# A hybrid decoder trunk: products of ones on TensorE in four waits, and another order of work at five places

## What was changed

`keep_running` multiplies `ones_r` by itself into a part of PSUM that nobody reads. It is called in the waits of the start, ahead of the second half of the output product, ahead of the first blocks of the second mixer, and in the last head. At the start the last of the eight squares is no longer added by VectorE: TensorE accumulates its four quarters with the folded sum of the other seven, and ScalarE's first `Ln` moves to the front. The other edits change orders: the gate weights of a head are loaded earlier; in head 0 one low part comes ahead of a convolution tile; the rounding of q and k of head 0 comes later among the gate rows, and three more tiles of a block come ahead of the transposed gate columns; in the output product the order of GpSimd's loads and VectorE's `first_tiles` differs; ahead of the second mixer's heads one block's weights are split before the forget-gate rows, and `SUM_AT` is 11.

```diff
--- before.py
+++ after.py
@@ -414,10 +414,16 @@
                 sp.wait_ge(slot_lo, prod(PAIRS - 1, 4) + 1)
                 load_half(1)
 
+            def load_gate_weights(h):
+                sp.dma_start(flat(wg[:, :, :]),
+                             gate_weights[ds(h, 1)].rearrange("a p n -> (a p) n")).then_inc(wg_loaded, 16)
+
             def load_head(h):
                 first = isinstance(h, int) and h == 0
                 if not first:
                     load(h * 2, 0)
+                    sp.wait_ge(wg_lo, h)
+                    load_gate_weights(h)
                     sp.wait_ge(qkv_mm, h * (2 * QT + CT) - CT)
                     if isinstance(h, int) and h == AH - 1:
                         sp.wait_ge(last_stored, 32)
@@ -432,10 +438,8 @@
                 for i in range(2):
                     sp.wait_ge(xm_stored[i], h * 32 + 32)
                 load_x(h, xmr, xm_d, xmr_loaded)
-                if not first:
-                    sp.wait_ge(gate_mm, h * (2 * QT + CT))
-                sp.dma_start(flat(wg[:, :, :]),
-                             gate_weights[ds(h, 1)].rearrange("a p n -> (a p) n")).then_inc(wg_loaded, 16)
+                if first:
+                    load_gate_weights(0)
 
             for i in range(X_PARTS):
                 w = HK // X_PARTS
@@ -742,30 +746,28 @@
                     if u < HK - 3:
                         load_rest(f, u + 2)
                 store_sum(f, HK - 2)
-                stored(f, HK - 2)
+                pool.wait_ge(prod_done, out_prod(f, last, 0) + 1)
                 if f == 0:
-                    pool.wait_ge(prod_done, out_prod(0, last, 0) + 1)
                     load_y(1, 0, 0, 0, Y_FIRST)
-                    load_rest(1, 0)
                 else:
-                    pool.wait_ge(prod_done, out_prod(1, last, 0) + 1)
                     load_h(0, 5)
                 pool.wait_ge(prod_done, out_prod(f, last, 1) + 1)
                 load_rest(f, HK - 1)
-                if f:
-                    pool.wait_ge(stage_loaded, 16 * 12)
-                    pool.wait_ge(prod_done, out_prod(1, last, 3) + 1)
-                    load_h(6, 6)
-                else:
+                if f == 0:
                     pool.wait_ge(prod_done, out_prod(0, last, 2) + 1)
                     load_y(1, 1, 1, 0, Y_FIRST)
                     pool.wait_ge(prod_done, out_prod(0, last, 3) + 1)
                     load_y(1, 1, 0, 0, Y_FIRST)
-                store_sum(f, HK - 1)
-                if f == 0:
                     pool.wait_ge(stage_loaded, 16 * 8)
                     for half, tokens in ((0, 0), (1, 1), (1, 0)):
                         load_y(1, half, tokens, Y_FIRST, HK)
+                    stored(0, HK - 2)
+                    load_rest(1, 0)
+                else:
+                    pool.wait_ge(stage_loaded, 16 * 12)
+                    pool.wait_ge(prod_done, out_prod(1, last, 3) + 1)
+                    load_h(6, 6)
+                store_sum(f, HK - 1)
 
 
             pool.wait_ge(f_row, 7)
@@ -811,7 +813,8 @@
             act.dma_start(bf[:, :], b_b_f.rearrange("a g -> g a")).then_inc(par_loaded, 16)
             act.dma_start(bg[:, :], a_b_gate.rearrange("a g -> g a")).then_inc(par_loaded, 16)
             act.wait_ge(const_ready, 5)
-            act.activation(ones_r[:, :], ones[:, :], ACT.Copy)
+            act.activation(rstd[:, 0:1], ones[:, 0:1], ACT.Ln).then_inc(rstd0_ready, 1)
+            act.activation(ones_r[:, :], ones[:, :], ACT.Copy).then_inc(rstd0_ready, 1)
 
             def round_slot(n, c, i):
 
@@ -841,7 +844,6 @@
                 if k >= 3:
                     act.wait_ge(sum0_ready, k - 2)
                 act.activation(acc0[:, :, :] if k == 0 else sqx[k % 2][:, :, :], x0[:, :, k, :], ACT.Square).then_inc(sq0_ready, 1)
-            act.activation(rstd[:, 0:1], ones[:, 0:1], ACT.Ln).then_inc(rstd0_ready, 1)
             for s in range(3):
                 round_first(s)
             act.wait_ge(sumsq_done, 1)
@@ -976,7 +978,7 @@
                         round_w(h * 2 + 2, 0)
                     if j == 2 * QT + 1 and not (isinstance(h, int) and h == AH - 1):
                         high_xc(h + 1)
-                    if first and j in (2, 4):
+                    if first and j in (2, 5):
                         p = 1 if j == 2 else 0
                         tanh_tile(PAIRS - 1, PAIRS // 2 + 1, p, 2)
                     if j == NJ - 1:
@@ -994,18 +996,19 @@
                 head_a1(h)
             head_a1(AH - 1)
 
+            def round_qk(h):
+                act.wait_ge(qk_loaded, h * 16 + 16)
+                act.activation(flat(qkh[:, :, :]), flat(qk2[:, :, :]), ACT.Copy).then_inc(qk_hi, 1)
+
             def gates():
 
                 act.wait_ge(grow, 3)
                 act.activation(gr["e"][:, :], gr["abs"][:, :], ACT.Exp, scale=-1.0).then_inc(gexp, 1)
                 act.wait_ge(gexp, 1)
                 act.activation(gr["e"][:, :], gr["e"][:, :], ACT.Ln, bias=1.0).then_inc(gexp, 1)
+                round_qk(0)
                 act.wait_ge(grow, 10)
                 act.activation(gr["floor"][:, :], gr["m"][:, :], ACT.Exp, scale=-1.0).then_inc(gexp, 1)
-
-            def round_qk(h):
-                act.wait_ge(qk_loaded, h * 16 + 16)
-                act.activation(flat(qkh[:, :, :]), flat(qk2[:, :, :]), ACT.Copy).then_inc(qk_hi, 1)
 
             def round_v(h):
                 act.wait_ge(v_loaded, h * 32 + 32)
@@ -1085,7 +1088,6 @@
             round_w(A2_0 + 2, 0)
             o_gate(0, 0, 1, ax[1], False)
             round_w(A2_0 + 3, 1)
-            round_qk(0)
             gates()
             o_gate(0, 0, 2, ax[0])
             act.activation(vh[0:MROWS, 0, :], rstd[0:MROWS, 0:DV], ACT.Copy, scale=0.0).then_inc(zeroed, 1)
@@ -1239,11 +1241,11 @@
             inv_sqrt(halves(ax[0]), RT[:, :], 1.0 / D, rtmp[:, :], AH + 2, two, ln_ready, rstd_ready)
 
 
+            round_w(B1_0 + 2, B1_0 % 2)
             act.wait_ge(f_row, 3)
             act.activation(fg["e"][:, :], fg["abs"][:, :], ACT.Exp, scale=-1.0).then_inc(gexp, 1)
             act.wait_ge(gexp, 4)
             act.activation(fg["l1"][:, :], fg["e"][:, :], ACT.Ln, bias=1.0).then_inc(gexp, 1)
-            round_w(B1_0 + 2, B1_0 % 2)
             act.wait_ge(xl_ready, 8 * HK + KT)
             for i in range(2):
                 act.wait_ge(rb_stored[i], 16 * HK)
@@ -1430,12 +1432,12 @@
                 dve.wait_ge(slot_lo, prod(n, i) + 1)
                 dve.tensor_tensor(tw[c % 2][:, :], tw[c % 2][:, :], raw[j], ALU.add).then_inc(t_dve, 1)
 
-            for k in range(1, HK):
+            for k in range(1, HK - 1):
                 dve.wait_ge(sq0_ready, k + 1)
                 if k > 1:
                     dve.wait_ge(sum0_ready, k - 1)
                 dve.tensor_tensor(acc0[:, :, :], acc0[:, :, :], sqx[k % 2][:, :, :], ALU.add).then_inc(sum0_ready, 1)
-            dve.wait_ge(sum0_ready, HK - 1)
+            dve.wait_ge(sum0_ready, HK - 2)
             dve.tensor_tensor(two(rtmp[:, :]), acc0[:, 0:2, :], acc0[:, 2:4, :], ALU.add).then_inc(sum0_ready, 1)
             for s in range(3):
                 low_first(s)
@@ -1478,7 +1480,7 @@
                 low = SQ[:, 4 + (q + 2) % 4, k0:k1, :]
                 dve.tensor_tensor(low, SR[:, (q + 2) % 4, k0:k1, :], SQ[:, q, k0:k1, :].bitcast(F32), ALU.subtract).then_inc(s_lo, 1)
 
-            dve.wait_ge(rstd0_ready, 2)
+            dve.wait_ge(rstd0_ready, 3)
             normed(0)
             for k in range(HK):
                 lows_x(k)
@@ -1667,8 +1669,9 @@
                 low_w(h * 2 + 2, 0)
                 if first:
                     finish_tile(PAIRS - 1, 0, 1, 2)
+                low_qkv(h, 4)
+                if first:
                     taps_tile(PAIRS // 2 + 1, 0, 2, range(TAPS - 1))
-                low_qkv(h, 4)
                 low_qkv(h, 5)
                 if first:
                     finish_tile(PAIRS - 1, 0, 0, 2)
@@ -1708,7 +1711,6 @@
                                      op0=ALU.mult, op1=ALU.max).then_inc(grow, 1)
             dve.memset(gr["one"][:, :], 1.0).then_inc(grow, 1)
             low_w(A2_0 + 3, 1)
-            low_qk(0)
             dve.wait_ge(gexp, 2)
             dve.scalar_tensor_tensor(out=gr["lf"][:, :], in0=gr["f"][:, :], scalar=0.0, in1=gr["e"][:, :],
                                      op0=ALU.min, op1=ALU.subtract).then_inc(grow, 1)
@@ -1720,6 +1722,7 @@
             dve.tensor_tensor_scan(gr["M"][:, :], gr["one"][:, :], gr["a"][:, :], 0.0, ALU.mult, ALU.max).then_inc(grow, 1)
             dve.wait_ge(grow, 8)
             dve.tensor_scalar(gr["negm"][:, :], gr["M"][:, :], -1.0, None, ALU.mult).then_inc(grow, 1)
+            low_qk(0)
             dve.tensor_tensor(gr["m"][:, :], gr["B"][:, :], gr["M"][:, :], ALU.add).then_inc(grow, 1)
 
             dve.wait_ge(a_tr, 1)
@@ -2070,9 +2073,9 @@
                 first_tiles(f, 0)
                 lows_first(f, HK - 1)
                 t_out(f, 0, False)
```

(37 more changed lines are left out.)

## What the kernel has to compute

```python
h = concat([meta_tokens, x])                       # 528 x 2048
h = h + mlstm_mixer(rmsnorm(h, a_norm), ...)       # 8 heads
#   x_m, o_pre, z = split(xn @ w_in, 3);  x_c = silu(conv4(x_m))
#   q, k = x_c @ w_q, x_c @ w_k;  v = x_m @ w_v    # by head
#   gates = q @ gw_q + k @ gw_k + v @ gw_v + b_gate; lf = cumsum(log_sigmoid(.))
#   chunked matrix memory, sigmoid(o_pre), norm by head, silu(z), @ w_out
h = h + fox_mixer(rmsnorm(h, b_norm), ...)         # 16 heads
#   q, k, v, f_pre, z = split(xn @ w_in); q, k normed by head
#   softmax(q k' + c_q - c_k) v, c = cumsum(log_sigmoid(f_pre + b_f)); silu(z), @ w_out
out = rmsnorm(h, final_norm)[16:]
```

## Where the time went without the edit

| quantity | value |
|---|---|
| time, median of 3 | 2948.73 us |
| profiled execution: time, span | 2946.24 us, 2944.3 us |
| mean granted TensorE clock | 0.992 |
| TensorE busy (PE) | 2843.4 us, 97% |
| VectorE busy (DVE) | 1903.6 us, 65% |
| ScalarE busy (ACT) | 1225.4 us, 42% |
| GpSimd busy (POOL) | 225.7 us, 8% |

### Its profile

How to read it: one execution, slowest core, us unless ns; L and a number is a source line. 1 busy time by engine, 2 the same in 40 slices (tenths; PEclk the granted TensorE clock), 3 DMA queues, 4 the chain that set the end, 5 groups by cost and what they waited for, 6 DMA issues and landing times.

```text
span 2944.3 us, 52637 instructions
## 1 busy us (share of the span) xinstructions
PE 2843.4 (97%) x20861; PEld 2702.1 (92%) x20861; DVE 1903.6 (65%) x2587; ACT 1225.4 (42%) x1599; POOL 225.7 (8%) x319
## 2 busy tenths in 40 slices
PE   6999999998999999999999999999999999999997
PEld 6899999998998999999999999899899898998786
DVE  7999999986564566656679889354454454544532
ACT  5444444444553443334343444433333433434322
POOL 0000000000000221122200000000000000000121
PEclk9999999999999999999999999999999999999998
DMA  4344444455554445444535545222222222222322
GB/s 175 132 144 149 140 137 143 151 174 207 211 215 164 148 161 172 138 154 154 173 122 178 176 137 182 98 90 79 75 90 89 78 83 84 75 93 75 131 86 85
DMA packets 87289, 393.51 MB, mean 134 GB/s; under 512 B 10880, under 2 KB 12032, under 8 KB 63008
## 3 DMA queue, kind: packets, MB, share of 16 engines
q1 hardware_dynamic: 60288, 277.98, 26.9%
q0 software_dynamic: 26704, 114.17, 11.4%
q10 hardware_dynamic: 208, 0.14, 0.0%
HBM read 326.35 MB, written 65.90 MB: 133 GB/s over the span
## 4 chain that ended last, share of the span: by engine, by line
PE 41%; DVE 4%; issue 2%; DMA 2%; ACT 1%; ACTq 0%; DVEq 0%; POOL 0%; POOLq 0%
PE mm L2281 31%; PE ax L2477 2%; PE mm L2645 2%; PE ax L2622 2%; PE mm L2622 2%; PE ax L2645 1%; DVE w_lo L1862 1%; DMA x_f<-h_scratch 1%; DVE tw L1922 0%; PE mm L2321 0%; PE ax L2682 0%; PE ax L2735 0%; ACT w_hi L1143 0%; DMA x_f<-y_scratch 0%; DMA w_raw<-in_slots_dram 0%
## 5 line engine op out<-in xcount | busy, mean ns | idle before, releaser
L2281 PE MATMUL mm<-xl,w_hi 128*128 128x264 f32 (+1 forms) x1824 | 504.0, 335 | 7.3 <-DVE w_lo L1375 6.1
L2281 PE MATMUL mm<-xh,w_hi 128*128 128x264 f32 (+1 forms) x1824 | 498.8, 332 | 4.7 <-DVE xl L1387 3.7
L2281 PE MATMUL mm<-xh,w_lo 128*128 128x264 f32 (+1 forms) x1628 | 466.5, 333 | 0.0
L1375 DVE TENSOR_TENSOR w_lo<-w_raw,w_hi 128x2048 fp32r<-128x2048 f32 x133 | 304.5, 2290 | 85.0 <-ACT w_hi L801 85.0
L2330 PE MATMUL mm<-xq,w_hi 128*128 128x264 f32 x2112 | 345.7, 285 | 0.0
L2281 PEld LDWEIGHTS mm<-xh,w_hi 128*128 128x128 f32 x1824 | 306.0, 189 | 40.4 <-DVE xl L1387 3.5
L2281 PEld LDWEIGHTS mm<-xl,w_hi 128*128 128x128 f32 x1824 | 303.6, 189 | 38.6 <-issue 8.1
L801 ACT ACTIVATE w_hi<-w_raw 128x2048 fp32r<-128x2048 f32 x133 | 253.6, 1907 | 125.1 <-PE mm L2281 115.1
L2281 PEld LDWEIGHTS mm<-xh,w_lo 128*128 128x128 f32 x1628 | 276.7, 189 | 30.4
L2330 PEld LDWEIGHTS mm<-xq,w_hi 128*128 128x128 f32 x2112 | 293.6, 189 | 0.5
L2381 PE MATMUL mm<-s,w_hi 128*128 128x264 f32 x1344 | 246.5, 284 | 5.0 <-DVE w_lo L1407 5.0
(11 more groups left out here) (411 smaller groups left out, 6110.1 us busy)
## 6 DMA issues: line engine op xcount, KB each, us to landing
w_raw<-in_weights_dram SPq DMA_DIRECT2D x132, 1024.0 KB, 4.8
w_raw<-in_slots_dram SPq DMA_DIRECT2D x184, 512.0 KB, 3.6
xm_scratch<-pad POOLq DMA_DIRECT2D x32, 264.0 KB, 3.1
xc_whole<-xc_scratch SPq DMA_DIRECT2D x8, 1056.0 KB, 6.9
xm_whole<-xm_scratch SPq DMA_DIRECT2D x8, 1056.0 KB, 4.8
qk_scratch<-qkv POOLq DMA_DIRECT2D x8, 1056.0 KB, 11.7
qk_whole<-qk_scratch POOLq DMA_DIRECT2D x8, 1056.0 KB, 5.2
xc_load<-xc_scratch POOLq DMA_DIRECT2D x32, 264.0 KB, 3.9
```

Of the source, the lines that this page charges most:

```text
L1375: dve.tensor_tensor(w_lo[par_][:, :], w_raw[par_][:, :], w_hi[par_][:, :].bitcast(F32), ALU.subtract).then_inc(w_lo_ready, 1)
L2281: i = pe.matmul(ps[:, at:at + n], w, v[:, t0:t0 + n], start=first and k == 0, stop=last and k == 2)
```

## Expected

TensorE was taken to bound the kernel almost everywhere, busy 2843.4 of 2944.3 us. Start 2.5, joins 8.5 and clock 2.5 us sum to 13.5 us, about 12.7 us after reordered loads: 2936 us, range 2926 to 2944 us.

## Timing with the edit

The kernel now needs 0.93% less time.

The changed kernel took 2920.3 us (median of four runs, 2918.09 to 2922.67) against 2948.0 us for the kernel before in the same comparison: a ratio of 0.9907, 95% interval 0.989 to 0.9924, or 27.7 us faster. The forecast was 2936 us. The profiled execution's span, from its first to its last instruction, fell from 2944.3 to 2917.9 us.

A forecast was written before the change was run, and what follows sets the result against it.

The forecast's parts named there:

- The joins: Gate products, gate columns and output product wait 15.1 us in all; the new orders should take rather more than half: 8.5 us.
- warning that work put back meets a later wait: At the joins, moved work meets a later wait, so only rather more than half of 15.1 us is won.
- The start: Kernel start: fold about 1.3 us earlier, quarters fit beside it, half of VectorE-limited clock gain kept: 2.5 us together.
- strongest way to slower: Products of ones delay real work, quarters cost 4.2 us, reordered splits only move waits: about 2955 us; chance of slower 0.05.
- The clock in the last head: Around the last head, clock 0.90 on average loses 5 us; products of ones in waits save half: 2.5 us.

## Looking back

### Why the prediction was wrong

The forecast was 2936 us with 2926 to 2944 us as range; the change measured 2920.3 us against 2948.0 us. The direction was right, the size less than half of what came: 12.7 us against 27.7 us.

**The main cause.** The new orders of work bring the whole gain. With them alone, the old start and no product of ones, the kernel took 2918.68 us against 2947.45 us, a ratio of 0.9894 (0.9878 to 0.9911), 28.8 us. TensorE's idle time fell from 100.9 to 84.4 us, and the same 20861 products took 2834.4 instead of 2843.4 us. The new start and the products of ones alone gave 2948.79 us, a ratio of 0.9999 (0.9989 to 1.0009).

**The joins, forecast at 8.5 us: the step that failed.** It counted three waits, 15.1 us in all (for `xq` in the output product, for the gate columns, for the split gate weights), and took rather more than half. With the orders alone those three came to 6.0 + 0.3 + 1.3 = 7.6 us, so 7.5 us went: that half was well judged, though nearly all of it at the gates and almost none at `xq`. Two things were left out.

- Other waits of TensorE in the same trace. Low weights ahead of blocks fell from 7.1 to 2.8 us, low weights in the output product from 5.4 + 1.0 to 2.1 us, the low part in the first head from 3.1 to 0.8 us: 10.9 us. The change moves the splits behind all of them, which the diff says outright; their rows stood beside the three. With the 7.5 us that makes 18.4 us, of which 16.5 us came through as less idle time.
- The clock behind a wait. After the first head's waits of 3.1 and 2.7 us the granted clock was 0.84 and 0.83 over 10 us, that is, partly at 1.2 instead of 2.4 GHz; with the waits gone it stayed at 1.00. Over the kernel the same products became 9.0 us shorter, and the clock rows lose 8.5 us less. The Trainium skill, in TensorE: Matmul & The Clock Gate, section "HAM oscillation — how this bites in real kernels", tells of such a mechanism in a loop that waits for DMA: TensorE idles between groups of matmuls, and the next group starts throttled. The trace agrees behind the wait of 3.1 us, where a gate product took 0.42 us at once instead of 0.28 us; behind the wait of 2.7 us the first four still took 0.28 to 0.30 us, and only the next ones were slow.

The forecast's warning that work put back meets a later wait held in one place: the first scores wait 2.3 instead of 0.7 us.

The gain adds up by place: with the orders of the heads and gate rows alone 13.1 us, with those of the output product alone 10.0 us, and 5.5 us in the trace of all orders where one block's weights are now split ahead of the second mixer's forget-gate rows: a wait of 3.8 us gone, and 1.7 us of clock behind it.

**The start, forecast at 2.5 us faster.** This had the wrong sign. The forecast let the four quarters fit beside the fold if the clock was high. But 60 products of ones took 13.03 us, 0.217 us each, ran to 22.3 us, and TensorE takes its work in order: the squares' sum came at 25.68 instead of 20.27 us and the first tiles at 33.86 instead of 29.16 us. Full speed of the first tiles gave back half of that; 2.3 us were lost by the third part of PSUM that they fill. The forecast also kept half of the clock's gain because VectorE is "busy for 23.35 of 25 us soon after"; that row is 100 to 125 us, and the one behind the start, 25 to 50 us, has 21.34 us. Its strongest way to slower named this danger, slow quarters at 4.2 us behind products of ones: they took 3.83 us. It came true at the start, but it was far too small to turn the whole. In the times this loss is not resolved: with the old start put back the changed kernel took 2918.48 us.

**The clock in the last head, forecast at 2.5 us.** This mechanism held where it was meant to: the clock rose from 0.71 and 0.77 to 1.00 and 1.00 in 10 us each, and the stretch from the last product ahead of the wait to the block product behind it took 19.21 us instead of 21.54 us, 2.3 us less; without products of ones, with the orders alone, it took 21.52 us. Of this the changed kernel kept 1.3 us, as its clock fell to 0.83 just behind. In the time of the whole it is not to be seen: with the new start and all products of ones but the old orders, the same stretch was 2.3 us shorter and the kernel no faster, because the start lost 3.2 us and the stretch from the end of the output product into the first blocks of the second mixer 3.0 us. Why that stretch lost time stays open.

### What to carry to other kernels

Go through all of TensorE's waits whose releasers a diff moves, not only the longest ones, and price each at its own length and at what the next rows show at the lower clock: here the waits made 16.5 us and the clock 9.0 us. Look first at the order in which VectorE and ScalarE come to what TensorE waits for; where a split or a scan can go ahead of work that nobody needs yet, the wait and the slow stretch go together. Unread products are work in an in-order queue: count their time at the slow rate. And read their effect place by place: a total of nothing hid 2.3 us gained in one wait and 3.2 us lost in another.

### What the hardware did that was not expected

Products of ones, 128 columns each, did not bring TensorE to its faster rate while squares were awaited: 60 of them, without a pause between, took 0.217 us each, and the eight matmuls of the quarters behind them 3.83 us, 0.48 us each; only in the next sum did four take 1.37 instead of 2.10 us, and 56 more products of ones then took 6.56 us, 0.117 us each. The profile's column of the granted clock reads 1.00 over this start, so these durations are all that shows it. The Trainium skill, in TensorE: Matmul & The Clock Gate, section "What you observe", shows back-to-back matmuls that go over to the faster rate within one short run. This row of 60 products did not.

Nor did such products keep the clock up in every wait: with 36 of them in the 5.2 us wait for the gate columns, 4.13 us of it filled, four products took 1.08 us shortly after the wait, as before, and 0.64 us only later. In the last head, with the waits filled as well, the clock was 1.00 over them; behind a later wait of 2.60 us it fell to 0.83 in the changed kernel and stayed at 1.00 in the kernel with the same products of ones and the old orders. What makes the difference stays open.
